# Modulation product turned round, x's second block loaded later, gating interleaved with attention and the last output sums split

**Trace summary.** How to read it: one execution, slowest core, us unless ns; L and a number is a source line. 1 busy time by engine, 2 the same in 40 slices (tenths; PEclk the granted TensorE clock), 3 DMA queues, 4 the chain that set the end, 5 groups by cost and what they waited for, 6 DMA issues and landing times.

```text
span 339.6 us, 4853 instructions; the slowest of 8 cores (331.9 to 339.6 us)
## 1 busy us (share of the span) xinstructions
PE 247.7 (73%) x1565; PEld 125.0 (37%) x1565; DVE 171.8 (51%) x290; ACT 133.7 (39%) x213; POOL 83.2 (25%) x106
## 2 busy tenths in 40 slices
PE   0032546699988999988959999796757998795190
PEld 0000113557435444543434444332433544443130
DVE  0005070365276243743998685624685355745644
ACT  0235300233642155453824355222751756834211
POOL 8400000000000113322594546315231302302301
PEclk9999995579997999997978999967999599879587
DMA  6999999999500096500840664869009903204203
GB/s 74 244 210 237 149 149 148 154 181 235 177 0 2 2 121 73 85 31 34 129 59 32 77 166 50 112 144 166 2 1 120 129 2 129 121 4 137 111 0 124
DMA packets 27413, 34.99 MB, mean 103 GB/s; under 512 B 4533, under 2 KB 20856, under 8 KB 27386
## 3 DMA queue, kind: packets, MB, share of 16 engines
q0 software_dynamic: 19744, 17.33, 39.4%
q1 hardware_dynamic: 7644, 17.35, 16.4%
HBM read 46.23 MB, written 5.77 MB: 153 GB/s over the span
## 4 chain that ended last, share of the span: by engine, by line
PE 48%; DVE 18%; DMA 14%; issue 9%; POOL 5%; ACT 4%; DVEq 1%; POOLq 0%; ACTq 0%
PE psb L494 46%; DMA arena<-wmod 14%; DVE arena L1184 2%; DVE arena L1166 2%; PE psb L746 2%; POOL arena L1279 2%; DVE arena L1182 2%; DVE arena L963 1%; DVE arena L1145 1%; DVE arena L1095 1%; DVE arena L1157 1%; DVE arena L1209 1%; DVE arena L1160 1%; ACT arena L921 1%; POOL arena L1256 1%
## 5 line engine op out<-in xcount | busy, mean ns | idle before, releaser
L494 PE MATMUL psb<-arena 128*128 128x512 bf16 (+10 forms) x1309 | 229.3, 337 | 75.2 <-ACT arena L776 33.1
L494 PEld LDWEIGHTS psb<-arena 128*128 128x128 bf16 (+5 forms) x1309 | 108.7, 109 | 189.3 <-issue 122.5
L912 ACT ACTIVATE arena<-psb 128x1024 bf16<-128x1024 f32 x32 | 32.1, 1030 | 17.6 <-PE psb L494 17.4
L938 DVE TENSOR_TENSOR arena<-arena 128x2048 f32<-128x2048 f32 x6 | 13.5, 2288 | 40.9 <-ACT arena L786 40.9
L1222 POOL DMA_DIRECT2D arena<-win x6 | 5.4, 910 | 112.1 <-PE psb L494 112.1
L746 PE MATMUL psb<-arena 128*128 128x129 bf16 x256 | 22.1, 236 | 7.8 <-ACT arena L912 4.8
L746 PEld LDWEIGHTS psb<-arena 128*128 128x128 bf16 x256 | 16.6, 105 | 15.8 <-issue 15.8
L1269 POOL TENSOR_TENSOR arena<-arena 128x512 f32<-128x512 f32 x12 | 16.1, 1343 | 22.8 <-DVE arena L1069 22.8
L1249 POOL TENSOR_TENSOR arena<-arena 128x512 bf16<-128x512 f32 (+1 forms) x12 | 13.7, 1157 | 26.1 <-DVE arena L1050 26.1
L776 ACT ACTIVATE arena<-arena 128x2048 bf16<-128x2048 f32 x6 | 11.4, 1909 | 15.2 <-DMA arena<-xT 15.2
L793 ACT ACTIVATE arena<-arena 128x512 bf16<-128x512 f32 x9 | 6.6, 801 | 25.5 <-DVE arena L955 23.4
(11 more groups left out here) (102 smaller groups left out, 222.3 us busy)
## 6 DMA issues: line engine op xcount, KB each, us to landing
arena<-win POOLq DMA_DIRECT2D x7, 1024.0 KB, 52.9
arena<-wmod POOLq DMA_DIRECT2D x6, 1024.0 KB, 27.1
arena<-xT SPq DMA_DIRECT2D x6, 1024.0 KB, 19.4
arena<-xtm SPq DMA_DIRECT2D x6, 512.0 KB, 3.6
arena<-wout POOLq DMA_DIRECT2D x2, 1024.0 KB, 13.7
yp<-arena SPq DMA_DIRECT2D x4, 512.0 KB, 2.9
ndk<-arena SPq DMA_DIRECT2D x4, 256.0 KB, 3.1
ndv<-arena SPq DMA_DIRECT2D x4, 256.0 KB, 5.0
```

The costliest lines, as they stand in the source:

```text
L494: return nc.tensor.matmul(out, lhsT=lhsT, rhs=rhs, start=start, stop=stop)
L912: a.activation(out=E[n % 4], in_=psb2(it), func=AF.Exp, scale=SCALE_ATT).then_inc(EV[it][0], 1)
L938: v.tensor_tensor(out=x_, in0=x_, in1=rstd[b % 2].unsqueeze(1).to_broadcast([128, 4, 512]), op=ALU.mult).then_inc(sem("xn"), 1)
```

**Timings so far.**

| before | |
|---|---|
| median of 3 runs | 340.72 us (339.9 to 341.24) |
| profiled execution | 340.62 us, span of its slowest core 339.6 us (cores 331.9 to 339.6) |
| PE busy | 247.7 us, 73% of the span |
| DVE, ACT, POOL busy | 51%, 39%, 25% |
| granted TensorE clock, mean | 0.893 on the slowest core |
| chain that ended last | PE 48%, DVE 18%, DMA 14%, issue 9%, POOL 5%, ACT 4% |

**Task.**

```python
m = einsum('...d,de->...e', silu(cvec), w_mod) + b_mod      # modulation; c_ctx for prompts, c for samples
shift, scale, gate = split(m, 3)
h = rmsnorm(x, norm_gain) * (1 + scale) + shift
gq, gk, gv, g_f, g_b, dq, dk, dv, z = project(h, w_in, ...) # one combined projection
o_gla = gla_bidirectional(gq, gk, gv, g_f, g_b, s0_f, s0_b) # gated linear attention, 4 heads, chunked scan
p = softmax(q . k * scale)                                  # two maps per head
o_diff = (p[:, 0] - lam * p[:, 1]) @ v                      # differential attention, 4 heads
o = concat([rmsnorm(o_gla), rmsnorm(o_diff) * (1 - lam_init)]) * silu(z)   # rmsnorm per head
x = x + gate * (o @ w_out)
y = rmsnorm(x, final_gain)
```

**Patch.** The modulation's weights become the stationary operand, so that its result comes out as columns and `mt` needs no product of its own; its bias arrives as columns too. The load of x's block 1 waits until the third modulation weight has landed, and that block's norm stands behind block 0's `h` in the list. Posts of the linear attention are interleaved with the first nine attention steps. The sample's attention heads are gated one head at a time (two tiles together) within the attention, and the output sums of tiles 4 and 5 take their first seven of eight parts (`op`) ahead of the last head's (`oq`). `ap` loses one small instruction.

```diff
-    for b in range(2):
-        o += [("sq", b), ("st", b), ("rs", b), ("xn", b)]
-    o += [("mr", nb) for nb in range(4)]
-    o += [("mt",), ("h", 0), ("h", 1)]
+    o += [("sq", 0), ("st", 0), ("rs", 0), ("xn", 0)] + [("md", nb) for nb in range(4)] + [("mt",), ("h", 0)]
+    o += [("sq", 1), ("st", 1), ("rs", 1), ("xn", 1), ("h", 1)]
...
+    steps = attention_steps()
     side = [[it] for it in (("gc", 0), ("gd", 0), ("gc", 1), ("oA",), ("ga", 0), ("gA", 0), ("gc", 2), ("ga", 1), ("gc", 3), ("gd", 1), ("go", 0),
-                            ("ga", 2), ("gA", 1), ("gc", 4))]
-    side += post(0, 0)[:2] + [[("ga", 3)]] + post(0, 0)[2:4] + [[("gc", 5)], [("gd", 2)], [("go", 1)]] + post(0, 0)[4:]
-    side += [[("gA", 2)], [("ga", 4)]] + post(2, 0)[:4] + [[("ga", 5)]] + post(2, 0)[4:] + [[("go", 2)]] + post(4, 0)
-    steps = attention_steps()
-    side += steps[:9]
+                            ("ga", 2), ("gA", 1), ("hs", 0, 0), ("gc", 4), ("hs", 1, 0), ("ga", 3), ("hp", 0, 0), ("gc", 5), ("gd", 2), ("hp", 1, 0),
+                            ("go", 1), ("gA", 2), ("ot", 0, 0), ("ga", 4), ("hs", 2, 0))]
+    side += [steps[0], [("ot", 1, 0)], [("hs", 3, 0)], [("ga", 5)], [("hp", 2, 0)], steps[1], [("hp", 3, 0)], [("go", 2)], steps[2],
+             [("ot", 2, 0)], [("hs", 4, 0)], steps[3], [("ot", 3, 0)], [("hs", 5, 0)], steps[4], [("hp", 4, 0)], steps[5], [("hp", 5, 0)], steps[6],
+             [("ot", 4, 0)], steps[7], [("ot", 5, 0)], steps[8]]
...
-    o += spread(steps[9:], ends)
-    for s in post(4, 1) + [[("op", 4)], [("op", 5)], [("fs", 4)], [("fs", 5)], [("fn", 4)], [("fn", 5)]]:
-        o += s
+    rest = steps[9:]
+    for h in range(3):
+        n = 6 * h + 6
+        rest[n] = rest[n] + [("hs", "s", h)]
+        rest[n + 1] = rest[n + 1] + [("hp", "s", h)]
+        rest[n + 3] = rest[n + 3] + [("ot", "s", h)]
+    o += spread(rest, ends)
+    o += [("op", 4), ("op", 5), ("hs", "s", 3), ("hp", "s", 3), ("ot", "s", 3)]
+    o += [("oq", 4), ("oq", 5), ("fs", 4), ("fs", 5), ("fn", 4), ("fn", 5)]
...                                                             # PE
-                    for which in range(2):
-                        for kc in range(8):
-                            c = (which * 8 + kc) * 2
-                            c0 = which * D + kc * 128
-                            ins = mm(psb(it)[:, c:c + 2], mrow_s[0:2, c0:c0 + 128], ident2, True, True)
+                elif k == "md":
+                    nb = it[1]
+                    P.wait_ge(sem("cs"), 1)
+                    P.wait_ge(sem("d_wm%d" % nb), 16)
+                    for i in range(4):
+                        c = (nb * 4 + i) * 2
+                        for kc in range(8):
+                            ins = mm(psb(it)[:, c:c + 2], wmb[nb][:, kc, i * 128:(i + 1) * 128], cs[:, kc, :], kc == 0, kc == 7)
...                                                             # PE, op
-                        for mc in range(8):
-                            o_ = (oT0 if mc < 4 else oT1)[T][:, mc % 4, :]
+                        for mc in range(8 if T < 4 else 7):
+                            if T >= 4 and mc >= 4:
+                                P.wait_ge(*EV[("ot", "s", mc - 4)])
+                            o_ = oT0[T][:, mc, :] if mc < 4 else oT1[:, T, mc - 4, :]
                             ins = mm(psb(it, nb), o_, woutb[:, mc, nb * 512:(nb + 1) * 512], mc == 0, mc == 7)
+                elif k == "oq":
+                    T = it[1]
+                    P.wait_ge(*EV[("ot", "s", 3)])
+                    for nb in range(2):
+                        mm(psb(("op", T), nb), oT1[:, T, 3, :], woutb[:, 7, nb * 512:(nb + 1) * 512], False, True).then_inc(sem("op_done"), 1)
...                                                             # DVE, mt and ap
-                    v.tensor_copy(out=modT.rearrange("p a b c -> p (a b c)"), in_=psb(it)[:, 0:32]).then_inc(EV[it][0], 1)
+                    V.wait_ge(*MM[("md", 3)])
+                    v.tensor_tensor(out=modT.rearrange("p a b c -> p (a b) c"), in0=psb(("md", 0))[:, 0:32].rearrange("p (a c) -> p a c", c=2),
+                                    in1=bmodT.unsqueeze(2).to_broadcast([128, 16, 2]), op=ALU.add).then_inc(EV[it][0], 1)
...
-                    c = V.step(v.tensor_scalar(out=r4[:, :, 1], in0=r4[:, :, 1], scalar1=nlam, scalar2=None, op0=ALU.mult))
-                    V.wait_ge(V.own, c)
...
-                    v.tensor_tensor(out=od[ci][:, :, h, :], in0=t1[:, :, 0], in1=t1[:, :, 1], op=ALU.add).then_inc(sem("od"), 1)
+                    v.scalar_tensor_tensor(out=od[ci][:, :, h, :], in0=t1[:, :, 1], scalar=nlam, in1=t1[:, :, 0], op0=ALU.mult,
+                                           op1=ALU.add).then_inc(sem("od"), 1)
...                                                             # SP
             for b in range(2):
+                if b == 1:
+                    S_.wait_ge(sem("d_wm2"), 16)
                 for hf in range(2):
                     q.dma_start(out=xu[b][:, hf * 4:(hf + 1) * 4, :], ...)
-            q.dma_start(out=bmod_s, in_=bmod_d[0:2 * D].partition_broadcast(2)).then_inc(sem("d_bmod"), 16)
```

More of the change, by code:

```diff
@@ L175, in evacuator @@
     return "D"
-NBANKS = {"st": 1, "mr": 1, "mt": 1, "gq": 1, "ab": 1, "tr": 1, "lr": 1, "gv": 1, "dq": 2, "rr": 1, "gb": 1, "dk": 2, "dp": 1, "tk": 1,
+NBANKS = {"st": 1, "mr": 1, "md": 1, "gq": 1, "ab": 1, "tr": 1, "lr": 1, "gv": 1, "dq": 2, "rr": 1, "gb": 1, "dk": 2, "dp": 1, "tk": 1,
           "dv": 1, "G": 1, "gz": 1, "gw": 1, "gc": 1, "gd": 1, "od": 1, "gA": 2, "oA": 2, "ga": 2, "go": 2, "ot": 1, "qk": 2, "av": 2, "op": 2}
@@ L196, in build_program @@
     wmod_d = din("wmod", [D, 3 * D])
-    bmod_d = din("bmod", [3 * D])
+    bmodT_d = din("bmodT", [128, 16])
+    bmod_d = din("bmodg", [D])
     win_d = din("win", [D, PROJ])
@@ L250, in last_read @@
                 return WHERE[("ap",) + it[1:3]]
+            if k == "md":
+                return WHERE[("mt",)]
+            if k == "op" and it[1] >= 4:
+                return WHERE[("oq", it[1])]
             return WHERE[it]
@@ L270, in build_program @@
                     BANKS[it], BEFORE[it] = BANKS[it[:3] + (0,)], []
+                elif k == "md" and it[1] > 0:
+                    BANKS[it], BEFORE[it] = BANKS[("md", 0)], []
                 else:
@@ L285, in build_program @@
                 EV[it] = EV[("hp", 2 * it[1] + 1, 0)]
+            if k == "md":
+                EV[it] = EV[("mt",)]
+            if k == "op" and it[1] >= 4:
+                EV[it] = EV[("oq", it[1])]
         MM = {it: (sem("mm_" + it[0]), NTH[it]) for it in ORDER if it[0] in NBANKS}
@@ L308, in build_program @@
         mhalf = z0.take([128, 4], F32)
-        ident2 = z0.take([2, 2], F32)
+        bmodT = z0.take([128, 16], F32)
         cvT = z0.take([128, 8, 2], F32)
@@ L351, in build_program @@
         z2 = zone(24 * 1024)
[L352 to L355, removed]
+        Gt = z2.take([128, 6, D], F32)
         z3 = zone(24 * 1024 + 128)
@@ L397, in build_program @@
         t = again(z6)
-        oT1 = [t.take([128, 4, 128], BF16) for _ in range(6)]
+        oT1 = t.take([128, 6, 4, 128], BF16)
         junk3 = t.take([128, D], F32)
@@ L457, in build_program @@
         POSTS = [it[1:] for it in ORDER if it[0] == "hs"]
+        OPS = [it for it in ORDER if it[0] == "op" and it[1] < 4 or it[0] == "oq"]
+        ONO = {it[1]: i + 1 for i, it in enumerate(OPS)}
         PNO = {p: i for i, p in enumerate(POSTS)}
@@ L530, in pe @@
                     P.wait_ge(sem("cs"), 1)
[L531 to L536, removed]
+                    wb, s, v = wslot(("mod", nb))
+                    P.wait_ge(s, v)
                     for kc in range(8):
@@ L706, in pe @@
                 elif k == "ot":
-                    _, T, half = it
-                    n = PNO[(T, half)]
+                    n = PNO[it[1:]]
                     P.wait_ge(sem("ogb"), n + 1)
-                    for h in range(4):
+                    for h in range(2 if it[1] == "s" else 4):
                         ins = mm(psb(it)[:, h * 128:(h + 1) * 128], ogb[n % 2][:, h * 128:(h + 1) * 128], ident, True, True)
@@ L752, in pe @@
                     P.wait_ge(*EV[("ot", T, 0)])
-                    P.wait_ge(*EV[("ot", T, 1)])
+                    if T < 4:
+                        P.wait_ge(*EV[("ot", T, 1)])
                     for nb in range(2):
-                        for mc in range(8):
-                            o_ = (oT0 if mc < 4 else oT1)[T][:, mc % 4, :]
+                        for mc in range(8 if T < 4 else 7):
+                            if T >= 4 and mc >= 4:
+                                P.wait_ge(*EV[("ot", "s", mc - 4)])
+                            o_ = oT0[T][:, mc, :] if mc < 4 else oT1[:, T, mc - 4, :]
                             ins = mm(psb(it, nb), o_, woutb[:, mc, nb * 512:(nb + 1) * 512], mc == 0, mc == 7)
-                        ins.then_inc(MM[it][0], 1)
+                        if T < 4:
```

(73 more changed lines are left out.)

3 lines of the change are left out of this document (removed).

**Outcome.** The edit saved 4.7% of the run time.

The changed kernel takes 325.45 us (median of 4 runs, 324.84 to 325.8) against 340.98 us before in the same session: a ratio of 0.9525, 95% interval 0.9446 to 0.9603. It is 15.5 us faster.

A forecast was written before the change was run, and what follows sets the result against it. Three places, each bounded by a different chain: fourth modulation weight, PE's waits for gated posts, the end after the last value product. 340.7 - 3 - 3 - 7 = 327.7 us, put at 328.5 for new waits, range 323 to 335.

The forecast's parts named there:

- Middle: Linear attention's gated posts: half of PE's 5.8 us of waits comes back, shorter `ap` adds a little; gain 3 us.
- Start: Before the first projection: 6.95 us of turning vanishes, fourth weight 1 us sooner, about 5 us handed back; gain about 3 us.
- End: From last value product to last norm: 28 of 36 products move under the last head's gate; gain 7 us.
- The strongest way to end slower: Inside the attention, ACT and PE wait some 20 times about 1 us; without start gain about 344 us; slower 0.07.

**Why the total came out inside the range, and where the sum was wrong.**

The prediction was 328.5 us (323 to 335), as 340.7 less 3 at the start, 3 in the middle and 7 at the end. The measured 325.45 us lies inside, faster as forecast, but two of the three terms were wrong and cancelled in part; that the total lies so near is luck.

**Middle: mechanism right, size wrong by far. This is the main cause of the measured 15.5 us: interleaving the posts of the linear attention with attention steps, which alone brought the kernel before from 341.9 to 330.0 us, and whose undoing alone brought the changed kernel from 325.5 to 333.6.** The prediction took half of TensorE's 5.8 us of waits for gated posts, with a little for the shorter combining step (`ap`), for the gain: 3 us. In fact those waits vanished whole, and 173.4 us passed between the first projection and the product of the modulation's gate rows, which stands behind the ninth attention step, where it had been 187.6 (means of the cores). The term left out two things.

First, TensorE at a wait loses more than the wait. For the same products of this stretch, in the mean of the cores, it was idle 23.1 us before and 14.3 after, and busy 164.5 us before and 159.1 after. With the old order alone put back into the changed kernel it was idle 19.4 us and busy 164.6: the order accounts for all of the shorter busy time and for 5.1 us of the idle time. The busy time goes with the granted clock: on the slowest core it stood at 0.83 and 0.91 of full in two windows of 20 us before (210 to 250 us), having fallen behind waits of 1.15 to 2.03 us for posts, and at 1.00 after. That the clock alone makes the busy time shorter was not separated by a run.

Second, the combining step that lost one small instruction sits on the chain: with that instruction put back alone the kernel took 329.6 us (326.6 to 331.9), 3 to 4 us more, and 5.5 us more in the mean of the cores, where the prediction had called it "a little".

**Start: wrong in sign.** The prediction expected 3 us: 6.95 us of turning products gone, the fourth modulation weight 1 us sooner, its products at the same 3.6 us, and about 5 us handed back because block 1's squares and sum over features now stand before the first projection. The first part came out larger than expected: the weight came 7.1 us sooner (46.07 against 53.15 us), its products took 0.99 us, and the modulated input began 17.5 us earlier on the slowest core. Nothing came of it: in the mean of the cores the first projection began 1.6 us later, and with the old start put back alone the kernel took 320.8 us, 4.6 us less. The failed step is that only block 1's sum stands between the modulated input and the projections. That sum was there, and took more than the 5 us: on the slowest core it ended at 61.5 us, 11 us behind block 0's modulated input (50.35 us). Behind it stood two walls that the sum had not counted.

The first is the projection's own weights. The earlier input frees x's buffer earlier, so 2 MB of x's block 2 are requested at 50.4 us instead of 68.0, beside those weights, whose last 64 KB landed at 68.7 us instead of 60.9. With block 2 held back until they had landed, they came at 62 us and the projection began 5.5 us earlier. The Trainium skill, "DMA: Bandwidth & Descriptors", section "Issuing engines are not separate DMA queues", says that transfers issued from different engines run on the same 16 DMA engines and interleave; the traces agree, with the 6.3 us (mean of the cores) by which the held-back load, issued by SyncE, shortened the landing of the weights, issued by GpSimd.

The second is VectorE at x's block 1. That block's second half landed at 57.6 us instead of 36.7, since its load now waits for the third modulation weight, so VectorE is at its norm just when the first projections' results have to be copied. With the first wall taken away TensorE waited 5.3 us there (4.3 in the mean of the cores), and the kernel gained only 1.3 us. That loading block 1 early again would free this wall is argued from the timeline; no run undid that load by itself.

Of the 4.6 us of loss the first projection shows 1.6, and the mean of the cores over all executions 2.3. The rest is the distance of the slowest core from that mean, 5.5 us after the change and 3.2 with the old start; why it grew stays open.

**End: mechanism right, 7 us expected, 5.0 measured on the slowest core.** The end itself did as forecast: 24.7 us before, 17.9 after, with 28 products under the last head's gate. The working behind it was less exact: the 36 products of 8.87 us that it divided by are 32 output products and four that turn gated heads, the 28 took 6.21 us after the change where 28/36 gave 6.9, and 6.9 and "perhaps 1" add to nearer 8 than 7. What was mis-sized is the price of gating three heads inside the attention, for which the forecast allowed 0.8 us on top of the sum: with the old end put back alone the kernel took 330.5 us, and the attention ahead of the end was 1.7 us shorter. In the mean of the cores the old end cost 6.9 us, 1.9 of them in an earlier stretch that this edit does not touch, so between 5 and 7 us is as much as is known.

The strongest way to end slower, some 20 waits of about 1 us, did not come: TensorE waited 2.4 us for the heads' gates and 2.4 us for posts from 235 to 312 us. Its 344 us do not add up either: 20 us on top of a kernel with 3 and 7 us gained, and nothing at the start, are about 351.

The parts undone one by one sum to 8.2 + 4.2 + 5.0 - 4.6 = 12.8 us of the 15.5 on the slowest core. In the mean of the cores they sum to 9.4 + 5.5 + 6.9 - 2.3 = 19.5 us of 17.3. They share stretches, and the runs of one kernel spread over 1 to 5 us, so the single parts are good to 1 or 2 us.

**What to carry to other kernels.**

Where TensorE waits in order for a chain through three other engines (square, power, multiply), put independent products between the parts of that chain; count as the gain not the wait alone but the stretch around it, read from TensorE's idle time, its busy time for the same products and the granted clock. Before moving the first thing that a stage waits for, look up when the second and third land, and what the earlier finish will release onto the same DMA engines. Four parts in one change need four undo runs: here one of them cost 4.6 us under a gain of 15.5.

**What the runs showed of the hardware that was not expected.**

The eight cores run one program, and before the change they took 186.9 to 188.0 us from the first projection to the product of the modulation's gate rows. After it they took 169.8 to 176.3 in one execution, and the span ran from 313.8 to 324.5 us. The difference goes with the granted clock. Windows of 20 us, 80 us behind the first projection, on core 0 and on core 3 of the same execution, each with the products behind the same short wait:

```profile
146.40:166.40 20.00, 17.25 (x125) 9.07 (x125) 14.81 (x22) 13.49 (x25) 8.99 (x7) 1.00 0.48 93
150.19 6.65 PE L511 MATMUL psb<-arena 128*128 128x512 bf16 x35 [1.73 <-DVE arena L1086]
```

```profile
149.10:169.10 20.00, 17.84 (x98) 8.37 (x97) 11.92 (x17) 11.09 (x20) 6.34 (x5) 0.91 0.21 46
155.36 8.34 PE L511 MATMUL psb<-arena 128*128 128x512 bf16 x36 [1.72 <-DVE arena L1086]
```

The first core stays at the upper level through the wait at which the second falls to the lower one, and the same run of products takes 6.65 us on the one and 8.34 on the other. Core 3 is the slowest of the eight, with a mean granted clock of 0.935; core 0, at 0.959, is the fastest.

The granted clock cannot be read everywhere. After the change it stands at 1.00 from 69 to 76 us on the slowest core, yet the first products of 512 columns there start 0.43 us apart, as far as the eight before the change that took 3.57 us, where eight others of the same shape took 1.89.

Thirty-two products with 128x128 stationary weights and two columns took 0.99 us, 31 ns each. The eight products that make the same result with the two columns stationary and 512 moving took 1.89 and 3.57 us before. The separate scaling by lambda, 128x2 elements, took 0.23 us alone and 1.23 to 1.25 us in three cases of the kernel before that started while GpSimd multiplied 128x512 elements. And x's first half landed later after the change, its square beginning at 19.70 us instead of 15.95, with an 8 KB load of short rows ahead of it on its queue; that this load is the reason was not tried.
